# Splitting expert weights two units at a time, in a ring of eight

### Which function is being tuned?

```python
def expert(args):
    xe, wg, wu, wd = args                      # (1024, 2816), (1024, 2816), (2816, 1024)
    return (jax.nn.silu(xe @ wg) * (xe @ wu)) @ wd

ys = lax.map(expert, (xs, w_gate, w_up, w_down))
ys = ys * gates[..., None].astype(ys.dtype)
out = jnp.zeros_like(xt).at[idx.reshape(-1)].add(ys.reshape(-1, D))
...
x = layer_norm(DEEPNORM_ALPHA * x + ffn, ln2_g[l], ln2_b[l])
```

### What was edited?

Two neighbouring units are now cast by one instruction and subtracted by one, over 2048 columns, at every even unit, and the ring of split slots has eight instead of six. The work at fixed units moves: the SiLU of a chunk from the sixth to the eighth unit after the chunk's end, the product from the seventh to the ninth, the high and low halves of the hidden rows from the sixth and seventh unit after their transposes to the eighth and ninth. The larger ring takes space from other tiles, which move; the buffers of the final norm now lie where other tiles of the experts were, and one wait at the end guards this.

```diff
-SPLIT = 6
+SPLIT = 8
...
-        gates = place("gates", 19904, 2, EXPERTS)
+        gates = place("gates", 52864, 2, EXPERTS)
...
-        w_parts = place("w_parts", 20480, 2, SPLIT, UW, dt=F32R)
+        w_parts = place("w_parts", 16384, 2, SPLIT, UW, dt=F32R)
...
-        fin = [place(f"fin{i}", at, D) for i, at in enumerate((16384, 17408, 18432, 51392))]
+        fin = [place(f"fin{i}", at, D) for i, at in enumerate((43712, 46784, 51392, 45760))]
...
-                    act.wait_ge(s_unit_in[n % RING], 16 * (n // RING + 1))
-                    if n >= SPLIT:
-                        act.wait_ge(s_unit, n - SPLIT + 1)
-                    nc.scalar.copy(w_parts[:, HI, n % SPLIT, :], raw[:, n % RING, :]).then_inc(s_hi, 1)
-                    if u - 6 in CHUNK_END:
-                        silu(e, CHUNK_END.index(u - 6))
-                    if u - 7 in CHUNK_END:
-                        silu_short(e, CHUNK_END.index(u - 7))
-                    if u - 6 in TURN_AT:
-                        hidden_high(e, TURN_AT.index(u - 6))
-                    if u == 5 and e:
+                    if u % 2 == 0:
+
+                        for j in range(2):
+                            act.wait_ge(s_unit_in[(n + j) % RING], 16 * ((n + j) // RING + 1))
+                        if n >= SPLIT:
+                            act.wait_ge(s_unit, n - SPLIT + 2)
+                        nc.scalar.copy(w_parts[:, HI, n % SPLIT:n % SPLIT + 2, :], raw[:, n % RING:n % RING + 2, :]).then_inc(s_hi, 2)
+                    if u - 8 in CHUNK_END:
+                        silu(e, CHUNK_END.index(u - 8))
+                    if u - 9 in CHUNK_END:
+                        silu_short(e, CHUNK_END.index(u - 9))
+                    if u - 8 in TURN_AT:
+                        hidden_high(e, TURN_AT.index(u - 8))
+                    if u == 7 and e:
                         ys_rows(e - 1)
-                    if u == 6 and e:
+                    if u == 8 and e:
                         ys_short(e - 1)
-                    if u == XS_TURN_AT + 7 and e < EXPERTS - 1:
+                    if u == XS_TURN_AT + 9 and e < EXPERTS - 1:
                         xs_copy(e + 1)
...
-                    dve.wait_ge(s_hi, n + 1)
-                    low(w_parts[:, LO, n % SPLIT, :], raw[:, n % RING, :], w_parts[:, HI, n % SPLIT, :]).then_inc(s_lo, 1)
-                    if u - 7 in CHUNK_END:
-                        hidden(e, CHUNK_END.index(u - 7))
-                    if u - 8 in CHUNK_END:
-                        hidden_short(e, CHUNK_END.index(u - 8))
-                    if u - 7 in TURN_AT:
-                        hidden_low(e, TURN_AT.index(u - 7))
-                    if u == XS_TURN_AT + 8 and e < EXPERTS - 1:
+                    if u % 2 == 0:
+                        dve.wait_ge(s_hi, n + 2)
+                        low(w_parts[:, LO, n % SPLIT:n % SPLIT + 2, :], raw[:, n % RING:n % RING + 2, :],
+                            w_parts[:, HI, n % SPLIT:n % SPLIT + 2, :]).then_inc(s_lo, 2)
+                    if u - 9 in CHUNK_END:
+                        hidden(e, CHUNK_END.index(u - 9))
+                    if u - 10 in CHUNK_END:
+                        hidden_short(e, CHUNK_END.index(u - 10))
+                    if u - 9 in TURN_AT:
+                        hidden_low(e, TURN_AT.index(u - 9))
+                    if u == XS_TURN_AT + 10 and e < EXPERTS - 1:
                         xs_low(e + 1)
...
+            dve.wait_ge(s_out[3], 16 * ((TILES - 3 + FIN_RING - 1) // FIN_RING))
```

More of the change, by code:

```diff
@@ L165, in build @@
         aff_e = place("aff_exp", 19872, 2, EXPERTS)
-        gates = place("gates", 19904, 2, EXPERTS)
-        idx = place("idx", 19952, 3, EXPERTS)[:, :, :].bitcast(U32)
+        gates = place("gates", 52864, 2, EXPERTS)
+        idx = place("idx", 52896, 3, EXPERTS)[:, :, :].bitcast(U32)
         sm = place("softmax_small", 20032, 4)
@@ L171, in build @@
         raw = place("raw_units", 0, RING, UW)
-        w_parts = place("w_parts", 20480, 2, SPLIT, UW, dt=F32R)
+        w_parts = place("w_parts", 16384, 2, SPLIT, UW, dt=F32R)
         xs_parts = place("xs_parts", 32768, 2, KT, CAP_S, dt=F32R)
         xs_short = place("xs_short", 50368, KT, P)
[L175 to L180, removed]
+        h_parts = place("h_parts", 34816, 2, FT, CAP_S, dt=F32R)
+        h_short = place("h_short", 40448, FT, CAP_P)
+        sg = place("silu_gate", 41152, 2, CHUNK)
+        hid = place("hidden", 42176, 2, CHUNK)
+        sg_p = place("silu_gate_short", 43200, 2, P)
+        hid_p = place("hidden_short", 43456, 2, P)
         xs = place("xs", 44736, D)
@@ L187, in build @@
         rows_p = place("last_rows_short", 50112, QUARTER)
-        fin = [place(f"fin{i}", at, D) for i, at in enumerate((16384, 17408, 18432, 51392))]
-        fin_stats = place("fin_stats", 19840, 2, 6)
-        idx_four = place("idx_four", 20064, 4)[:, :].bitcast(U32)
-        out_idx = place("out_idx", 20048, 2)[:, :].bitcast(U32)
+        fin = [place(f"fin{i}", at, D) for i, at in enumerate((43712, 46784, 51392, 45760))]
+        fin_stats = place("fin_stats", 52848, 2, 6)
+        idx_four = place("idx_four", 52948, 4)[:, :].bitcast(U32)
+        out_idx = place("out_idx", 52944, 2)[:, :].bitcast(U32)
         nmr = place("minus_mean_rstd", 52832, TILES)
```

### Where does the old version spend its time?

The page is one execution under the profiler, slowest core; times in us unless marked ns, Lnnn a source line. Parts: engine busy times, 40 slices in busy tenths (PEclk is TensorE's granted clock), DMA queues, the critical chain, the costliest instruction groups (busy, mean ns, idle before and its releaser), DMA issues.

```text
span 2844.5 us, 50577 instructions
## 1 busy us (share of the span) xinstructions
PE 2703.0 (95%) x21253; PEld 2137.1 (75%) x21253; DVE 1868.8 (66%) x2268; ACT 1572.1 (55%) x2008; POOL 184.8 (6%) x155
## 2 busy tenths in 40 slices
PE   8999888899299999999999999999999999999996
PEld 8998777778177777777777777777777777777764
DVE  4431388755676767666766666666767766767688
ACT  3202478722066666666666666666666666666654
POOL 0100000000000000000000000000000000000054
PEclk9999999999599999999999999999999999999998
DMA  5000110222457888778787887878888887878795
GB/s 179 31 31 15 44 43 29 89 86 93 173 189 287 277 290 304 276 281 286 278 292 282 294 286 274 291 271 295 297 274 295 298 281 276 294 271 298 272 333 201
DMA packets 293024, 636.93 MB, mean 224 GB/s; under 512 B 22356, under 2 KB 68308, under 8 KB 292756
## 3 DMA queue, kind: packets, MB, share of 16 engines
q1 hardware_dynamic: 282140, 601.05, 58.4%
q0 software_dynamic: 9024, 26.87, 3.5%
q10 hardware_dynamic: 1632, 5.77, 0.5%
HBM read 607.34 MB, written 26.28 MB: 223 GB/s over the span
## 4 chain that ended last, share of the span: by engine, by line
PE 86%; DVE 7%; ACT 2%; issue 2%; DMA 1%; POOL 1%; SPq 0%; ACTq 0%; DVEq 0%; POOLq 0%
PE banks L683 16%; PE banks L437 12%; PE banks L642 11%; PE banks L643 11%; PE banks L644 11%; PE banks L659 11%; PE banks L696 5%; PE banks L541 2%; PE banks L528 2%; DVE w_parts L962 1%; PE banks L671 1%; ACT probsT L804 1%; PE banks L486 1%; PE banks L519 1%; DMA raw_units<-in_w_gate 1%
## 5 line engine op out<-in xcount | busy, mean ns | idle before, releaser
L962 DVE TENSOR_TENSOR w_parts<-raw_units,w_parts 128x1024 fp32r<-128x1024 f32 x1056 | 1287.0, 1233 | 592.0 <-ACT w_parts L916 551.5
L916 ACT CAST w_parts<-raw_units 128x1024 fp32r<-128x1024 f32 x1056 | 1106.5, 1052 | 734.5 <-PE banks L644 344.7
L642 PE MATMUL banks<-w_parts,xs_parts 128*128 128x512 f32 (+1 forms) x1536 | 583.7, 380 | 9.3 <-DVE w_parts L962 9.3
L643 PE MATMUL banks<-w_parts,xs_parts 128*128 128x512 f32 (+1 forms) x1536 | 573.0, 373 | 0.0
L644 PE MATMUL banks<-w_parts,xs_parts 128*128 128x512 f32 (+1 forms) x1536 | 572.9, 373 | 0.0
L683 PE MATMUL banks<-w_parts,h_parts 128*128 128x512 f32 x2112 | 505.6, 396 | 5.9 <-DVE h_parts L962 4.2
L683 PEld LDWEIGHTS banks<-w_parts,h_parts 128*128 128x128 f32 x2112 | 392.1, 189 | 102.9 <-issue 17.2
L642 PEld LDWEIGHTS banks<-w_parts,xs_parts 128*128 128x128 f32 x1536 | 290.2, 189 | 98.8 <-issue 40.5
L644 PEld LDWEIGHTS banks<-w_parts,xs_parts 128*128 128x128 f32 x1536 | 290.3, 189 | 51.2
L643 PEld LDWEIGHTS banks<-w_parts,xs_parts 128*128 128x128 f32 x1536 | 290.6, 189 | 47.8
L659 PE MATMUL banks<-raw_units,xs_short 128*32 128x256 f32 (+1 forms) x6144 | 324.1, 363 | 0.0
(11 more groups left out here) (177 smaller groups left out, 2119.9 us busy)
## 6 DMA issues: line engine op xcount, KB each, us to landing
raw_units<-in_w_gate SPq DMA_DIRECT2D x352, 512.0 KB, 7.2
raw_units<-in_w_up SPq DMA_DIRECT2D x352, 512.0 KB, 8.0
raw_units<-in_w_down SPq DMA_DIRECT2D x352, 512.0 KB, 8.0
win_raw<-in_w_in SPq DMA_DIRECT2D x10, 1024.0 KB, 5.2
relT<-rel_bias SPq DMA_DIRECT2D x8, 960.0 KB, 4.5
x_rows<-x SPq DMA_DIRECT2D x10, 512.0 KB, 2.6
acc_rows<-ax SPq DMA_DIRECT2D x10, 512.0 KB, 2.6
fin<-acc_rows POOLq DMA_DIRECT2D x10, 512.0 KB, 7.8
```

The lines of the kernel that those rows point to most:

```text
L642: nc.tensor.matmul(out, xs_parts[:, HI, k, :], w_hi, start=k == 0, stop=False)
L643: nc.tensor.matmul(out, xs_parts[:, LO, k, :], w_hi, start=False, stop=False)
L916: nc.scalar.copy(w_parts[:, HI, n % SPLIT, :], raw[:, n % RING, :]).then_inc(s_hi, 1)
L962: return nc.vector.tensor_tensor(out, whole, high.bitcast(F32), ALU.subtract)
```

### How long did it take before?

| | us |
|---|---|
| median of three runs | 2848.04 |
| profiled execution | 2846.27 |
| its span | 2844.5 |
| TensorE matmul busy | 2703.0 (95%) |
| VectorE busy | 1868.8 (66%) |
| ScalarE busy | 1572.1 (55%) |
| low half of a unit, VectorE, L962, 1056 times | 1.233 each, 1287.0 in all |
| high half of a unit, ScalarE, L916, 1056 times | 1.052 each, 1106.5 in all |
| chain that ended last | PE 86%, DVE 7%, ACT 2% |

### What did the forecast say?

The prediction took TensorE to bound the expert loop. Its terms, 48 + 10 + 2 - 6 = 54 us over 2848, gave 2902 us, range 2868 to 2932.

### Did it help?

Change in run time: +4.3%.

The changed kernel took 2970.43 us (median of four runs, 2963.25 to 2972.22) against 2847.84 us before: a ratio of 1.0428, 95% interval 1.0415 to 1.0441. It is 4.3% slower, some 123 us.

A forecast was written before the change was run, and what follows sets the result against it.

The forecast's parts named there:

- cheaper splitting buys nothing: Expert loop: TensorE is busy 700.00 of 700 us, so cheaper splitting on ScalarE and VectorE gains nothing there by itself.
- the down projection would wait about 3 us in each expert: Before the down projection: TensorE waits about 3 us or more per expert for chunk 3's low half, 16 x 3 = 48 us.
- the waits before the transposes would cost 10 us: Before the transposes: gate products fall behind just-loaded units 16 and 17; 10 us taken for all such chunks.
- the last expert would win back 6 us: Near the end, TensorE idles 8.2 of 80 us; a lead of eight units and fewer instructions may recover about 6.
- 2 us lost at the start: At the start: the first pair must be split whole before TensorE starts, costing about 2 us once.
- the sum of 54 us: Whole kernel: the terms 48 + 10 + 2 - 6 us, added to 2848 us.

The follow-up runs named there:

- the pairs-only kernel: The changed kernel with SiLU, product, hidden-row halves and the output and token copies back at their old units; 2852.43 us, 1.0018 of the time before.

### Why was the prediction right in its direction and wrong in its size?

The main cause, outright: TensorE waits for work that VectorE does only after splitting a pair of units whose loads were begun too late for it. In each of 16 experts the down projection waits some 3 us for the low half of chunk 3's hidden rows, which now stands behind units 48 and 49 (55.7 us in all, against 5.9 before), and the transposes of the chunks wait for the product of the prompt's tokens, which stands behind the first pair of the next batch (34.5 us, against none). Behind many of these waits TensorE runs at its lower clock for a few microseconds. Both the pair and the new place are needed for the loss: with pairs and the work at its old units the kernel took 2852.4 us, with the work at its new units and one unit split at a time 2847.3, with both 2970.4, against 2847.8 before. The forecast was 54 us slower (2902 us), and the slowdown was 123.

- **That cheaper splitting buys nothing.** Right. VectorE's splitting fell by 77.6 us and ScalarE's by 98.5, and with the work at its old units the kernel still was 0.2% slower than before. The Trainium skill (VectorE: DVE Perf Modes, section The TRN2 errata) gives a float32 addition of two tensors of N columns (N + 151) / 0.96 ns, which is 2291 ns for 2048; the trace has 2.29 us for the subtraction in its timeline and agrees. The saving is real, but not on the path that sets the end.
- **That the down projection would wait about 3 us in each expert, 48 us in all, for the low half of chunk 3.** Right, in path and in size: its idle time rose by 49.8 us, and with only the two halves of the hidden rows put back at their old units the kernel took 2871.8 us, 98.6 less than the changed one, without a wait there. The forecast let the pair land 4.8 to 6.0 us after its first load was issued, an estimate whose earlier end no row of the kernel before showed; at the wait in the chain it was 5.05.
- **What was left out of that term: TensorE's clock behind the wait.** In one expert, after 3.19 us of idling, the granted clock fell for a while: 1.00 in the first 1.5 us of the down projection and 0.51, the lower of the two levels (1.2 of 2.4 GHz), in the next two. The first 24 matmuls then took 7.32 us instead of 5.71. The clock fell in 13 of the 16 experts; in the other three, after waits of 2.83, 2.99 and 3.03 us, the clock stayed at 1.00 and the first 24 matmuls took 5.7 us. Over the run the down projection's matmuls took 524.6 us instead of 505.6, and they were back at 503.2 when the wait was removed. So the slower matmuls cost half the idle time again at the wait shown (1.6 us on 3.19), and about 0.4 of it over the run (19.0 on 49.8). The forecast put this at nothing. The Trainium skill (TensorE: Matmul & The Clock Gate, section What's actually happening) says that the throttled clock is the default and that activity releases it; the trace agrees in so far as matmuls at half the clock follow the wait, and the clock reads 1.00 again from 1556 to 1562 us, after TensorE has been busy throughout.
- **That the waits before the transposes would cost 10 us.** The path was right, but this is the term that failed most: they cost 34.5 us of idle time, and 8.8 us more in slower transposes and prompt matmuls (57.1 instead of 54.0, and 298.6 instead of 292.9 us). Four things were taken too lightly. The 10 us were not worked out: the one chunk looked at came out 0.2 us late, with the pair's cast at the latest 5.7 us after the batch's first load was issued (1570.20 - 1564.51). In the chain of the changed kernel, where such a pair stands on it, the second load landed anything from 5.2 to 7.6 us after that issue, and a late landing is waited out in full while an early one gives nothing back. On VectorE the low half of the previous chunk stands between the product and the prompt's product and delays the latter by some 0.5 us; it was not counted, and with the halves at their old units the idle time fell to 22.7 us. In the last expert, where VectorE also works on the final norm, three waits of 2.8 to 3.6 us add up to 9.8. And the clock can fall here too: behind a wait of 1.94 us, at 1399.62 us, it read 0.50 for 2 us. It does not fall behind every wait: after one of 2.32 us, at 1251.16 us, it stayed at 1.00.
- **That the last expert would win back 6 us, for 2 us lost at the start.** The first subtraction of an expert's weights ended 2.2 us later (792.57 us in the pairs-only kernel, 790.34 before), so that term held. The gain did not come: from the end of the fifteenth expert's matmuls to the end of the program the changed kernel took 167.5 us, the kernel before 159.3. With pairs and the work at its old units that part took 163.7 us, and the run was 4.6 us slower in all, not 4 faster. From 2720 to 2810 us, in the last expert, the chain of that run goes for 46% over GpSimd's steps of the final norm, some of which became slower (below), where in the kernel before it goes for 38% over VectorE's splitting. That this is what took the gain is argued and not shown, as no run took it apart.

In terms of the sum of 54 us: the down projection's waits came to 49.8 us against 48, the transposes' to 34.5 against 10, and the slower matmuls behind both to 27.8 against nothing, together 112.1 of the 117.0 us between the profiled spans. The 6 us at the end were not won.

### What carries over to other kernels?

When a step is made coarser, look at what stands behind it in the same engine's order: a pair is ready only when its second load has landed and both halves are done, and everything that is queued behind it inherits that lateness. Put work that the bounding engine waits for behind steps whose inputs arrived long ago; two units earlier was worth 118 us here, and the same two units cost nothing in all with the finer step. And count a wait of the matmul engine as longer than its idle time, since what follows it may run at the lower clock.

### What did the runs show of the hardware that had not been expected?

One step of GpSimd takes longer wherever units are split in pairs. The adding scatter of the expert outputs took 2.07 us in the kernel before and with single units at the new places, and 3.21 to 3.24 us in all four kernels with pairs. From the groups of GpSimd, 800 to 2690 us, in the kernel before:

```profile
L1333 POOL DMA_INDIRECT acc_rows<-ys,idx x15 | 31.1, 2073 | 1725.0 <-ACT ys_prompt L897 1725.0
```

with single units at the new places:

```profile
L1335 POOL DMA_INDIRECT acc_rows<-ys,idx x14 | 29.0, 2072 | 1618.5 <-ACT ys_prompt L897 1618.5
```

and with pairs at the old places:

```profile
L1340 POOL DMA_INDIRECT acc_rows<-ys,idx x15 | 48.5, 3236 | 1715.1 <-ACT ys_prompt L897 1715.1
```

Most of the time this is off the path. In the last expert, where the final norm goes through GpSimd, it is not. With pairs at the old places one column of rstd took 1.62 us on average instead of 1.32, the variance step 1.19 instead of 0.86, the gain 3.11 instead of 2.75; with single units at the new places they took 1.28, 0.77 and 2.60. The step with the mean does not follow this: it took 0.99 us before, 1.34 with pairs at the old places, but 1.52 with single units. The Trainium skill (SBUF — State Buffer, Who interferes with whom) says that a VectorE instruction with two inputs in SBUF contends with a GpSimd instruction that reads SBUF, and that the order of issue decides which of them is blocked. The three slower steps fit that, since the subtraction now lasts 2.29 us instead of 1.23; no run took it apart (ScalarE's casts became longer too), and spans on GpSimd are rough.
